# MLA attention in a two-branch decoder layer: q and k projected pair by pair inside the attention loop, four banks for the outputs, a VectorE reciprocal

## The chip, the cores and the metric

The kernel runs on the 8 NeuronCores of one Trainium2 chip. Each core computes 2 of the 16 sequences and there is no traffic between cores. The metric is the device time of the slowest core, in microseconds (us).

## The reference

One decoder layer on x of shape (16, 2048, 1024). The parts that matter here, cut short:

```python
h    = rmsnorm(x, norm_in_g)
proj = h @ w_in                     # cq 384, ckv 256, kr 32, gate_mla 512, then the GLA and merge parts
q    = rmsnorm(cq) @ w_uq           # 8 heads x (64 nope + 32 rope); rope on the last 32
k,v  = rmsnorm(ckv) @ w_ukv         # 8 heads x (64 k_nope + 64 v)
k_rope = rope(kr)                   # one for all heads
sc   = (q_nope.k_nope + q_rope.k_rope) * 96**-0.5, causal mask
o    = softmax(sc) @ v
y_a  = (o * silu(gate_mla)) @ w_mla_br
...                                 # GLA branch, merge, w_out, per-layer embeddings, final norm
```

## The kernel before

For each of its 2 sequences a core runs three passes one after the other: M (the MLA branch, `pass_M`), G (the GLA branch) and P (merge, output projection, embeddings, final norm). A pass ends in `S.flush()`, where each engine waits for all others. Only pass M is touched by the change.

All instructions are recorded by `S.add` in program order, each engine runs its own in that order, and the scheduler puts in semaphore waits by tags. Each PSUM bank has one tag `("ps", b)`. An instruction that reads a bank counts as its writer too, so that two readers of one bank follow each other. Dependent instructions on the same VectorE or ScalarE also wait through a semaphore.

Pass M goes over 4 groups `g` of 512 tokens:

1. Group start. The rope tables: a chain on VectorE on `scr` with two Sin on ScalarE. Then `proj` and `lowrank_norm` for cq (3 chunks) and ckv (2 chunks), with Square on ScalarE and a copy on VectorE out of each bank; a matmul with ones; the gate through Silu; and k_rope with 7 copies of it.
2. q and k of all 8 heads (lines 413 to 432 of the kernel). For each head 3 matmuls with `wuq`, 3 with `wuqs`, a copy of 64 rows to `qT` on ScalarE, and three VectorE operations of 32 rows for rope (cos product, sin product, sum). Then for each head 2 matmuls with `wkk` and a copy to `kT`, in turns on VectorE and ScalarE.
3. V for 4 token tiles: 2 matmuls, then a copy to `Ve` on VectorE and one to `Vo` on ScalarE.
4. Attention for 4 pairs of heads `i`. A pair begins with `stageM(g + 1, i)` if there is a next group: a load of 128 rows of x, their RMS statistics on ScalarE (Square, Ln, Exp), the product `hn` on VectorE, 8 transposes on TensorE into bank 0, and a copy to `hT`. Then come `nk` = 4(g+1) key tiles for two heads, so 8, 16, 24 and 32 steps in the four groups. Step n puts its scores into a bank of the ring `pj()`, takes Exp on ScalarE into one of three `pT` buffers, and multiplies by `tri` on VectorE on the diagonal. The product with V of step n-1 is issued on TensorE after the scores of step n. The first head adds up in bank 5, the second in bank 6. The columns of ones in `Ve` and `Vo` make half of the rows of the result the softmax sums.
5. End of a pair, called the normalizer here: 1/sum as exp(-ln(sum)), four ScalarE instructions of 64x512 (Ln, Exp for the first head, Ln, Exp for the second); two VectorE copies that move the halves to the rows where they are needed; a product with the gate `sg`; and two products with banks 5 and 6 into `uaT`.

The ring `pj()` is banks 1 to 4 in turn, for projections, q, k, V and scores alike. Bank 0 is for transposes.

Of the kernel before, what the change touches and what calls it, by code (L numbers as in the profile page):

```python
# [9 lines left out]
AF = mybir.ActivationFunctionType  # L10
ALU = mybir.AluOpType
# [15 lines left out]
class Sched:  # L27
# [12 lines left out]
        self.readers = {}  # L40

    def add(self, eng, fn, R=(), W=(), dma=False, stream=None):
        R = tuple(R) + tuple((r[0], r[1], h) for r in R if r == ("scr", 0) for h in ("a", "b"))
        W = tuple(W) + tuple((r[0], r[1], h) for r in W if r == ("scr", 0) for h in ("a", "b"))
        op = _Op()
        op.eng, op.fn, op.dma, op.inc, op.idx = eng, fn, dma, False, 0
        op.key = ("dma", stream) if dma else ("eng", eng)
        op.pos = len(self.ops)
        best = {}
        W = tuple(W) + tuple(r for r in R if isinstance(r, tuple) and r[0] == "ps" and r not in W)  # L50

        def dep(d, kind):
            if d is None or d is op:
                return
            if (not d.dma) and d.eng == eng and not dma:
                if eng == "tensor":
                    return
            cur = best.get(d.key)
            if cur is None or d.pos > cur.pos:
                best[d.key] = d  # L60

        for r in R:
            dep(self.last_w.get(r), "raw")
        for r in W:
            dep(self.last_w.get(r), "waw")
            for rd in self.readers.get(r, ()):
                dep(rd, "war")
        op.waits = list(best.values())
        for d in op.waits:
            d.inc = True  # L70
        for r in W:
            self.last_w[r] = op
            self.readers[r] = []
        for r in R:
            lst = self.readers.setdefault(r, [])
            for i, o in enumerate(lst):
                if o.key == op.key:
                    lst[i] = op
                    break
            else:  # L80
                lst.append(op)
        self.ops.append(op)
        return op
# [94 lines left out]
def build(debug=False, nseq=2, ng=4, passes="MGP", cut=99):  # L178
# [33 lines left out]
    with top:  # L212
# [6 lines left out]
        S = Sched(nc, top)  # L219
# [5 lines left out]
        uaT = sb(top, "uaT", [128, 4, SEQ], BF16)  # L225
# [39 lines left out]
        def pass_M(s):  # L265
            with contextlib.ExitStack() as st_:
                wM = sb(st_, "wM", [128, 8, 1152], BF16)
                wkr = sb(st_, "wkr", [128, 8, 192], BF16)
                wuq = sb(st_, "wuq", [128, 3, 768], BF16)
# [42 lines left out]
                for t in range(4):  # L312
                    stageM(0, t)
                r64 = slice(64, 96)
                pj_rot = [1, 2, 3, 4]
                pj_i = [0]

                def pj():
                    b = pj_rot[pj_i[0] % 4]
                    pj_i[0] += 1  # L320
                    return b

                for g in range(ng):
# [86 lines left out]
                    if cut == 4:  # L410
                        S.flush()
                        return
                    for h in range(8):
                        ba, bb = pj(), pj()
                        for c in range(3):
                            S.mm(ps[ba][0:96, :], wuq[:, c, 96 * h:96 * h + 96], cqn[:, c, :], c == 0, c == 2,
                                 ["wuq"] + CQN, [("ps", ba)])
                        for c in range(3):
                            S.mm(ps[bb][0:96, :], wuqs[:, c, 96 * h:96 * h + 96], cqn[:, c, :], c == 0, c == 2,
                                 ["wuqs"] + CQN, [("ps", bb)])  # L420
                        S.copy("scalar", qT[0:64, h, :], ps[ba][0:64, :], [("ps", ba)], [("qTn", h)])
                        S.tt("vector", scr[r64, 0, :], ps[ba][r64, :], cos2[r64, :], ALU.mult, [("ps", ba), "cos2"], [("scr", 0)])
                        S.tt("vector", scr[r64, 1, :], ps[bb][r64, :], sin2[r64, :], ALU.mult, [("ps", bb), "sin2"], [("scr", 1)])
                        S.tt("vector", qT[r64, h, :], scr[r64, 0, :], scr[r64, 1, :], ALU.add,
                             [("scr", 0), ("scr", 1)], [("qTr", h)])
                    for h in range(8):
                        b = pj()
                        for c in range(2):
                            S.mm(ps[b][0:64, :], wkk[:, c, 64 * h:64 * h + 64], ckvn[:, c, :], c == 0, c == 1,
                                 ["wkk"] + CKV, [("ps", b)])  # L430
                        S.copy("scalar" if h % 2 else "vector", kT[0:64, h, c0g:c0g + 512], ps[b][0:64, :],
                               [("ps", b)], [("kTn", h, g)])
                    for t in range(4):
                        T = g * 4 + t
                        b = pj()
# [7 lines left out]
                    if cut == 5:  # L443
                        S.flush()
                        return
                    nk = 4 * (g + 1)
                    for i in range(4):
                        hA, hB = 2 * i, 2 * i + 1
                        if g + 1 < ng:
                            stageM(g + 1, i)  # L450
                        steps = [(j, hh) for j in range(nk) for hh in (0, 1)]
                        pend = None
                        for n, (j, hh) in enumerate(steps):
                            h = hA if hh == 0 else hB
                            r = j - 4 * g
                            c0 = 128 * r if r > 0 else 0
                            gj = j // 4
                            b = pj()
                            slot = n % 3
                            S.mm(ps[b][:, c0:512], kT[0:96, h, j * 128:(j + 1) * 128], qT[0:96, h, c0:512], True, True,  # L460
                                 [("kTn", h, gj), ("kTr", h, gj), ("qTn", h), ("qTr", h)], [("ps", b)])
                            S.act(pT[slot][:, c0:512], ps[b][:, c0:512], AF.Exp, [("ps", b)], [("pT", slot)], scale=SCALE)
                            if r >= 0:
                                S.tt("vector", pT[slot][:, c0:c0 + 128], pT[slot][:, c0:c0 + 128], tri[:, 0, :], ALU.mult,
                                     [("pT", slot), "tri"], [("pT", slot)])
                            if pend is not None:
                                pend()
                            ob = 5 + hh
                            if hh == 0:
                                lhsT = Ve[:, j, i, :]  # L470
                                orow = slice(0, 128)
                                vr = [("Ve", j), "Vones"]
                            else:
                                lhsT = Vo[:, j, i, :]
                                orow = slice(0, 128)
                                vr = [("Vo", j), "Vones"]

                            def pend(ob=ob, orow=orow, c0=c0, lhsT=lhsT, slot=slot, j=j, vr=vr):
                                S.mm(ps[ob][orow, c0:512], lhsT, pT[slot][:, c0:512], j == 0, j == nk - 1,
                                     vr + [("pT", slot)], [("ps", ob)])  # L480
                        pend()
                        if cut == 6:
                            S.flush()
                            return
                        S.act(scr[64:128, 0, :], ps[5][64:128, :], AF.Ln, [("ps", 5)], [("scr", 0, "a")])
                        S.act(scr[64:128, 0, :], scr[64:128, 0, :], AF.Exp, [("scr", 0, "a")], [("scr", 0, "a")], scale=-1.0)
                        S.act(scr[0:64, 0, :], ps[6][0:64, :], AF.Ln, [("ps", 6)], [("scr", 0, "b")])
                        S.act(scr[0:64, 0, :], scr[0:64, 0, :], AF.Exp, [("scr", 0, "b")], [("scr", 0, "b")], scale=-1.0)
                        S.copy("vector", scr[0:64, 2, :], scr[64:128, 0, :], [("scr", 0, "a")], [("scr", 2)])
                        S.copy("vector", scr[64:128, 2, :], scr[0:64, 0, :], [("scr", 0, "b")], [("scr", 2)])  # L490
                        S.tt("vector", scr[:, 1, :], scr[:, 2, :], sg[:, i, :], ALU.mult, [("scr", 2), ("sg", i)], [("scr", 1)])
                        S.tt("vector", uaT[0:64, i, c0g:c0g + 512], ps[5][0:64, :], scr[0:64, 1, :], ALU.mult,
                             [("ps", 5), ("scr", 1)], [("uaT", i, g)])
                        S.tt("vector", uaT[64:128, i, c0g:c0g + 512], ps[6][64:128, :], scr[64:128, 1, :], ALU.mult,
                             [("ps", 6), ("scr", 1)], [("uaT", i, g)])
                if debug:
                    S.dma("sync", dbg_ua[s][:, :, 0:ng * 512], uaT[:, :, 0:ng * 512], [("uaT", i, g) for i in range(4) for g in range(ng)], ["dbg_ua"], "dbg")
                S.flush()
# [416 lines left out]
```

How the kernel before makes its waits and increments, by code:

```python
            def body(eng):  # L110
                seen = seen_all[engname]
                for op in per_eng[engname]:
                    for d in op.waits:
                        if seen.get(d.key, 0) < d.idx:
                            eng.wait_ge(sems[d.key], d.idx)
                            seen[d.key] = d.idx
                    ins = op.fn(eng)
                    if op.inc:
                        ins.then_inc(sems[op.key], 16 if op.dma else 1)
                for k, v in finals.items():
                    if seen.get(k, 0) < v:
                        eng.wait_ge(sems[k], v)
                        seen[k] = v
```

## Time and profile before

| | |
|---|---|
| time, median of 2 runs | 3383.87 us (3360.71 and 3407.02) |
| the profiled execution's own time | 3355.82 us |
| its span on the slowest core (core 2) | 3354.1 us |
| spans of the 8 cores | 3337.0 to 3354.1 us |
| mean granted TensorE clock, by core | 0.762 to 0.767 |
| busy share: TensorE, ScalarE, VectorE, GpSimd | 60%, 42%, 35%, 4% |

The busy shares are averages over three unlike passes, so no engine can be called the bound from them. They have to be read by pass, and within pass M by place: which wait ends last there. PE is TensorE, DVE is VectorE, ACT is ScalarE. In rows of a timeline, the bracket tells how long the engine stood idle before the instruction and what released it; "x3" means three instructions merged to one row.

### The profile page before, as it was taken

To read this page: it belongs to the slowest core of one execution; us is meant where nothing else is said; L and a number is where in the kernel's file an instruction comes from. 1 tells how busy PE (TensorE), PEld (TensorE's weight loads), DVE (VectorE), ACT (ScalarE), POOL (GpSimd) and SP (SyncE) were. 2 spreads that over 40 slices of the span, in tenths; PEclk is the share of its full clock that TensorE was granted. 3 is DMA by queue.
4 is the path that set the end of the run, shared out by engine and by line. 5 is a ranking of instruction groups with operands and counts; after the bars stand their busy time and mean duration, and the time that the engine had idled before them with its cause. 6 is when DMAs were issued, how large, how long until landed. Compare 5 with 4: busy or idle time off the path is not lost. (4 is left out here: it accounts for less than half of the span.)

```text
span 3354.1 us, 30773 instructions; the slowest of 8 cores (3337.0 to 3354.1 us)
## 1 busy us (share of the span) xinstructions
PE 1997.4 (60%) x8456; PEld 829.6 (25%) x8456; DVE 1167.7 (35%) x2016; ACT 1402.0 (42%) x2846; POOL 118.0 (4%) x134
## 2 busy tenths in 40 slices
PE   5566666366663756656455676673666637566564
PEld 2122121133321322222222221211333313222231
DVE  5444241233332233332354442412332232333323
ACT  3544546433332343342435445464333323433424
POOL 0000000000000100001000000000000001000010
PEclk9687788677775878778776777876777758787787
DMA  5000000460003010010050000004600030100100
GB/s 102 26 14 13 14 1 1 89 112 20 19 7 82 16 38 23 31 29 27 27 98 26 20 7 14 1 1 88 109 25 19 7 82 16 38 28 27 29 27 27
DMA packets 50054, 115.77 MB, mean 35 GB/s; under 512 B 7742, under 2 KB 20832, under 8 KB 49888
## 3 DMA queue, kind: packets, MB, share of 16 engines
q0 software_dynamic: 28768, 39.41, 7.9%
q1 hardware_dynamic: 21120, 74.40, 6.9%
q8 instruction: 73, 1.20, 0.2%
q14 instruction: 93, 0.76, 0.1%
HBM read 136.42 MB, written 16.78 MB: 46 GB/s over the span
## 5 line engine op out<-in xcount | busy, mean ns | idle before, releaser
L153 ACT ACTIVATE pT<-ps 128x512 bf16<-128x512 f32 (+3 forms) x640 | 335.7, 533 | 226.4 <-PE ps L140 195.8
L140 PE MATMUL ps<-qT,kT 96*128 96x512 bf16 (+3 forms) x640 | 272.6, 435 | 0.1
L153 ACT ACT_TABLE_LOAD x134 | 171.9, 1283 | 239.3 <-PE ps L140 99.6
L140 PE MATMUL ps<-hTP,wP 128*128 128x512 bf16 x1024 | 255.7, 395 | 7.5 <-DVE hTP L158 7.5
L161 DVE TENSOR_TENSOR pT<-pT,tri 128x128 bf16<-128x128 bf16 x256 | 57.8, 226 | 478.5 <-ACT pT L153 478.0
L153 ACT ACTIVATE junkP<-xtP 128x1024 bf16<-128x1024 f32 x96 | 101.2, 1054 | 246.5 <-DVE xtP L161 198.9
L140 PE MATMUL ps<-pT,Ve 128*128 128x512 bf16 (+1 forms) x320 | 131.8, 412 | 100.4 <-DVE pT L161 43.3
L140 PE MATMUL ps<-pT,Vo 128*128 128x512 bf16 (+1 forms) x320 | 131.3, 410 | 60.6 <-DVE pT L161 36.9
L143 PE MATMUL ps<-ident,hn 128*128 128x128 bf16 x256 | 32.4, 306 | 217.5 <-DVE hn L169 217.5
L140 PE MATMUL ps<-wpg,x1nT 128*128 128x512 bf16 x512 | 154.1, 467 | 0.0
L140 PE MATMUL ps<-hT,wM 128*128 128x512 bf16 x576 | 151.7, 428 | 3.0 <-DMA wM<-w_in 1.8
L140 PE MATMUL ps<-hTG,wG 128*128 128x512 bf16 x512 | 132.0, 420 | 23.1 <-DMA wG<-w_in 12.2
L140 PE MATMUL ps<-wo,mg 128*128 128x512 bf16 x512 | 128.4, 408 | 19.4 <-POOL mg L161 19.4
L140 PEld LDWEIGHTS ps<-hTP,wP 128*128 128x128 bf16 x1024 | 102.4, 101 | 137.1 <-issue 24.7
L140 PE MATMUL ps<-wG,hTG 128*128 128x256 bf16 (+1 forms) x512 | 132.4, 432 | 0.0
L140 PE MATMUL ps<-wpl,pTP 128*128 128x512 bf16 x128 | 57.8, 603 | 119.9 <-DVE pTP L158 119.9
L143 PE MATMUL ps<-ident,hnP 128*128 128x128 bf16 x256 | 25.1, 256 | 173.0 <-DVE hnP L169 172.8
L157 ACT CAST Sb<-Sf 64x512 bf16<-64x512 f32 x32 | 19.8, 618 | 206.2 <-DVE Sf L169 206.2
L161 POOL TENSOR_TENSOR mg<-t,t 128x512 bf16<-128x512 bf16 x64 | 73.7, 1151 | 770.8 <-DVE t L161 770.8
L143 PE MATMUL ps<-ident,hnG 128*128 128x128 bf16 x256 | 32.3, 305 | 112.5 <-DVE hnG L169 92.5
L161 DVE TENSOR_TENSOR t<-ps,sa 128x512 bf16<-128x512 f32 x64 | 44.3, 692 | 157.5 <-PE ps L140 107.0
L140 PEld LDWEIGHTS ps<-pT,Ve 128*128 128x128 bf16 x320 | 31.7, 99 | 269.8 <-issue 269.3
(158 smaller groups left out, 3264.8 us busy)
## 6 DMA issues: line engine op xcount, KB each, us to landing
xt<-x SPq DMA_DIRECT2D x32, 512.0 KB, 3.6
xtG<-x SPq DMA_DIRECT2D x32, 512.0 KB, 4.7
xtP<-x SPq DMA_DIRECT2D x32, 512.0 KB, 4.3
out<-ot SPq DMA_DIRECT2D x32, 512.0 KB, 2.9
wP<-w_in POOLq DMA_DIRECT2D x2, 4096.0 KB, 61.0
wG<-w_in POOLq DMA_DIRECT2D x2, 2048.0 KB, 27.3
wo<-w_out POOLq DMA_DIRECT2D x2, 2048.0 KB, 72.5
wpg<-w_pg POOLq DMA_DIRECT2D x2, 2048.0 KB, 82.9
```

The source lines that it names most:

```text
L140: return self.add("tensor", lambda e: e.matmul(out, lhsT=lhsT, rhs=rhs, start=start, stop=stop), R, W)
L143: return self.add("tensor", lambda e: e.transpose(out=out, in_=in_, identity=ident), R, W)
L153: return self.add("scalar", lambda e: e.activation(out=out, in_=in_, func=func, **kw), R, W)
L157: return self.add(eng, lambda e: e.copy(out=out, in_=in_), R, W)
L161: return self.add(eng, lambda e: e.tensor_tensor(out=out, in0=in0, in1=in1, op=op), R, W)
```

## The change

- The ring `pj()` has 3 banks (1 to 3) and no longer 4.
- q and k are projected for one pair of heads at a time, by a function `qk(i)`. `qk(0)` stands after V and before the attention loop; `qk(i + 1)` is issued inside pair i, in its step n = 3, after the product with V of step 2. For each head it is the same 8 matmuls. The copies to `qT` and `kT` are all on VectorE.
- The output banks are 4 and 5 for even pairs, 6 and 7 for odd pairs.
- The normalizer: in place of four ScalarE instructions and two VectorE copies there are two VectorE reciprocals of 64x512 that read the sums in PSUM and write the half of `scr` where they are needed. The three products stay.
- The tags of the two halves of `scr` are gone.

```diff
-                pj_rot = [1, 2, 3, 4]
+                pj_rot = [1, 2, 3]
...
-                    b = pj_rot[pj_i[0] % 4]
+                    b = pj_rot[pj_i[0] % 3]
...
-                    for h in range(8):
-                        ba, bb = pj(), pj()
...
-                        S.copy("scalar", qT[0:64, h, :], ps[ba][0:64, :], [("ps", ba)], [("qTn", h)])
...
-                    for h in range(8):
-                        b = pj()
...
-                        S.copy("scalar" if h % 2 else "vector", kT[0:64, h, c0g:c0g + 512], ps[b][0:64, :],
-                               [("ps", b)], [("kTn", h, g)])
+                    def qk(i):
+                        for h in (2 * i, 2 * i + 1):
+                            ba, bb = pj(), pj()
+                            for c in range(3):
+                                S.mm(ps[ba][0:96, :], wuq[:, c, 96 * h:96 * h + 96], cqn[:, c, :], c == 0, c == 2,
+                                     ["wuq"] + CQN, [("ps", ba)])
+                            for c in range(3):
+                                S.mm(ps[bb][0:96, :], wuqs[:, c, 96 * h:96 * h + 96], cqn[:, c, :], c == 0, c == 2,
+                                     ["wuqs"] + CQN, [("ps", bb)])
+                            S.copy("vector", qT[0:64, h, :], ps[ba][0:64, :], [("ps", ba)], [("qTn", h)])
+                            S.tt("vector", scr[r64, 0, :], ps[ba][r64, :], cos2[r64, :], ALU.mult, [("ps", ba), "cos2"], [("scr", 0)])
+                            S.tt("vector", scr[r64, 1, :], ps[bb][r64, :], sin2[r64, :], ALU.mult, [("ps", bb), "sin2"], [("scr", 1)])
+                            S.tt("vector", qT[r64, h, :], scr[r64, 0, :], scr[r64, 1, :], ALU.add,
+                                 [("scr", 0), ("scr", 1)], [("qTr", h)])
+                            b = pj()
+                            for c in range(2):
+                                S.mm(ps[b][0:64, :], wkk[:, c, 64 * h:64 * h + 64], ckvn[:, c, :], c == 0, c == 1,
+                                     ["wkk"] + CKV, [("ps", b)])
+                            S.copy("vector", kT[0:64, h, c0g:c0g + 512], ps[b][0:64, :], [("ps", b)], [("kTn", h, g)])
...
+                    qk(0)
                     for i in range(4):
                         hA, hB = 2 * i, 2 * i + 1
+                        obA = 4 if i % 2 == 0 else 6
+                        obB = obA + 1
...
+                            if n == 3 and i + 1 < 4:
+                                qk(i + 1)
                         pend()
...
-                        S.act(scr[64:128, 0, :], ps[5][64:128, :], AF.Ln, [("ps", 5)], [("scr", 0, "a")])
-                        S.act(scr[64:128, 0, :], scr[64:128, 0, :], AF.Exp, [("scr", 0, "a")], [("scr", 0, "a")], scale=-1.0)
-                        S.act(scr[0:64, 0, :], ps[6][0:64, :], AF.Ln, [("ps", 6)], [("scr", 0, "b")])
-                        S.act(scr[0:64, 0, :], scr[0:64, 0, :], AF.Exp, [("scr", 0, "b")], [("scr", 0, "b")], scale=-1.0)
-                        S.copy("vector", scr[0:64, 2, :], scr[64:128, 0, :], [("scr", 0, "a")], [("scr", 2)])
-                        S.copy("vector", scr[64:128, 2, :], scr[0:64, 0, :], [("scr", 0, "b")], [("scr", 2)])
-                        S.tt("vector", scr[:, 1, :], scr[:, 2, :], sg[:, i, :], ALU.mult, [("scr", 2), ("sg", i)], [("scr", 1)])
...
+                        S.recip(scr[0:64, 0, :], ps[obA][64:128, :], [("ps", obA)], [("scr", 0)])
+                        S.recip(scr[64:128, 0, :], ps[obB][0:64, :], [("ps", obB)], [("scr", 0)])
+                        S.tt("vector", scr[:, 2, :], scr[:, 0, :], sg[:, i, :], ALU.mult, [("scr", 0), ("sg", i)], [("scr", 2)])
```

## Rows read from the trace of the kernel before

**Rows 1.** The page: span, and TensorE's busy time, share and instructions.
```profile
span 3354.1 us, 30773 instructions; the slowest of 8 cores (3337.0 to 3354.1 us)
PE 1997.4 (60%) x8456; PEld 829.6 (25%) x8456; DVE 1167.7 (35%) x2016; ACT 1402.0 (42%) x2846; POOL 118.0 (4%) x134
```

**Rows 2.** Busy time by stretch: pass M of sequence 1 and 2 (clock behind POOL).
```profile
0.00:631.40 631.40, 386.36 (x1428) 132.66 (x1428) 247.82 (x484) 327.90 (x597) 5.93 (x11) 0.81 0.10 23
...
1678.00:2312.00 634.00, 397.71 (x1428) 134.30 (x1428) 247.66 (x481) 329.20 (x597) 6.88 (x9) 0.76 0.10 22
```

**Rows 3.** TensorE's waits in the first pass M: us in total, times, longest.
```profile
PE ps L143 <- DVE hn L169: 105.3, 16, 18.8
...
PE ps L140 <- DVE scr L161: 26.8, 32, 1.4
```

**Rows 4.** Timeline, end of pair 0 and start of pair 1 in group 1.
```profile
222.03 0.22 DVE L161 TENSOR_TENSOR pT<-pT,tri 128x128 bf16<-128x128 bf16 x1 [0.38 <-ACT pT L153]
222.16 0.59 ACT L153 ACTIVATE scr<-ps 64x512 f32<-64x512 f32 x1 [0.23 <-PE ps L140]
222.41 0.27 PE L140 MATMUL ps<-pT,Vo 128*128 128x128 bf16 x1 [0.34 <-DVE pT L161]
...
225.50 0.69 DVE L161 TENSOR_TENSOR scr<-scr,sg 128x512 f32<-128x512 f32 x1
...
227.81 1.28 DVE L169 SCALAR_TENSOR_TENSOR hn<-xt,stM,gin_bc 128x1024 bf16<-128x1024 f32 x1
...
229.25 1.01 PE L143 MATMUL ps<-ident,hn 128*128 128x128 bf16 x8 [6.57 <-DVE hn L169]
```

**Rows 5.** Timeline, group 2: q and k of eight heads, V, start of pair 0.
```profile
320.14 0.81 PE L140 MATMUL ps<-cqn,wuq 128*96 128x512 bf16 x3
...
322.06 1.50 DVE L158 COPY kT<-kT 32x512 bf16<-32x512 bf16 x7
...
323.48 0.68 DVE L161 TENSOR_TENSOR scr<-ps,cos 32x512 f32<-32x512 f32 x1
324.08 0.68 DVE L161 TENSOR_TENSOR scr<-ps,sin 32x512 f32<-32x512 f32 x1
...
324.87 0.68 DVE L161 TENSOR_TENSOR qT<-scr 32x512 bf16<-32x512 f32 x1
...
325.65 0.69 DVE L161 TENSOR_TENSOR scr<-ps,cos 32x512 f32<-32x512 f32 x1
...
344.22 1.72 DVE L158 CAST Ve<-ps 128x256 bf16<-128x256 f32 x4 [0.29 <-PE ps L140]
...
349.42 1.28 DVE L169 SCALAR_TENSOR_TENSOR hn<-xt,stM,gin_bc 128x1024 bf16<-128x1024 f32 x1 [3.48 <-ACT stM L153]
...
350.85 1.01 PE L143 MATMUL ps<-ident,hn 128*128 128x128 bf16 x8 [5.44 <-DVE hn L169]
```

**Rows 6.** Timeline, group 3: end of pair 0, start of pair 1, with no stageM.
```profile
536.59 0.23 DVE L161 TENSOR_TENSOR pT<-pT,tri 128x128 bf16<-128x128 bf16 x1 [0.62 <-ACT pT L153]
...
537.09 1.01 PE L140 MATMUL ps<-qT,kT 96*128 96x512 bf16 x2
...
541.58 0.58 PE L140 MATMUL ps<-pT,Ve 128*128 128x512 bf16 x1 [3.48 <-DVE uaT L161]
...
543.43 0.59 PE L140 MATMUL ps<-pT,Ve 128*128 128x512 bf16 x1
```

**Rows 7.** Timeline, start of group 2: what TensorE waits for.
```profile
302.18 1.89 DVE L158 COPY scr<-ps 128x512 f32<-128x512 f32 x3 [1.44 <-ACT sq L153]
302.22 1.56 PE L140 MATMUL ps<-sq,ones_bf 128*128 128x512 bf16 x3 [5.64 <-ACT sq L153]
```

**Rows 8.** Instruction groups by shape (busy us, mean ns), first 650 us: VectorE casts out of PSUM.
```profile
L158 DVE CAST kT<-ps 64x512 bf16<-64x512 f32 x16 | 10.6, 681 | 2.8 <-PE ps L140 2.7
...
L158 DVE CAST Ve<-ps 128x256 bf16<-128x256 f32 x16 | 6.8, 425 | 1.9 <-PE ps L140 1.8
```

More of the change, by code:

```diff
@@ L42, in add @@
     def add(self, eng, fn, R=(), W=(), dma=False, stream=None):
-        R = tuple(R) + tuple((r[0], r[1], h) for r in R if r == ("scr", 0) for h in ("a", "b"))
-        W = tuple(W) + tuple((r[0], r[1], h) for r in W if r == ("scr", 0) for h in ("a", "b"))
         op = _Op()
@@ L412, in pass_M @@
                         return
-                    for h in range(8):
-                        ba, bb = pj(), pj()
[L415 to L420, printed above, removed]
-                        S.copy("scalar", qT[0:64, h, :], ps[ba][0:64, :], [("ps", ba)], [("qTn", h)])
[L422 to L425, printed above, removed]
@@ L426, in pass_M @@
-                    for h in range(8):
-                        b = pj()
-                        for c in range(2):
-                            S.mm(ps[b][0:64, :], wkk[:, c, 64 * h:64 * h + 64], ckvn[:, c, :], c == 0, c == 1,
-                                 ["wkk"] + CKV, [("ps", b)])
-                        S.copy("scalar" if h % 2 else "vector", kT[0:64, h, c0g:c0g + 512], ps[b][0:64, :],
-                               [("ps", b)], [("kTn", h, g)])
+                    def qk(i):
[17 more added lines that the diff above has]
+                            S.copy("vector", kT[0:64, h, c0g:c0g + 512], ps[b][0:64, :], [("ps", b)], [("kTn", h, g)])
@@ L467, in pass_M @@
                                 pend()
-                            ob = 5 + hh
                             if hh == 0:
-                                lhsT = Ve[:, j, i, :]
-                                orow = slice(0, 128)
-                                vr = [("Ve", j), "Vones"]
-                            else:
[L474 to L479, printed above, removed]
+                                ob, lhsT, vr = obA, Ve[:, j, i, :], [("Ve", j), "Vones"]
+                            else:
+                                ob, lhsT, vr = obB, Vo[:, j, i, :], [("Vo", j), "Vones"]
@@ L480, in pend @@
+                            def pend(ob=ob, c0=c0, lhsT=lhsT, slot=slot, j=j, vr=vr):
+                                S.mm(ps[ob][:, c0:512], lhsT, pT[slot][:, c0:512], j == 0, j == nk - 1,
                                      vr + [("pT", slot)], [("ps", ob)])
+                            if n == 3 and i + 1 < 4:
+                                qk(i + 1)
                         pend()
-                        if cut == 6:
-                            S.flush()
-                            return
@@ L490, in pass_M @@
-                        S.copy("vector", scr[64:128, 2, :], scr[0:64, 0, :], [("scr", 0, "b")], [("scr", 2)])
-                        S.tt("vector", scr[:, 1, :], scr[:, 2, :], sg[:, i, :], ALU.mult, [("scr", 2), ("sg", i)], [("scr", 1)])
[L492 to L495, printed above, removed]
+                        S.recip(scr[0:64, 0, :], ps[obA][64:128, :], [("ps", obA)], [("scr", 0)])
@@ new lines, in pass_M @@
+                        S.recip(scr[64:128, 0, :], ps[obB][0:64, :], [("ps", obB)], [("scr", 0)])
+                        S.tt("vector", scr[:, 2, :], scr[:, 0, :], sg[:, i, :], ALU.mult, [("scr", 0), ("sg", i)], [("scr", 2)])
+                        S.tt("vector", uaT[0:64, i, c0g:c0g + 512], ps[obA][0:64, :], scr[0:64, 2, :], ALU.mult,
+                             [("ps", obA), ("scr", 2)], [("uaT", i, g)])
+                        S.tt("vector", uaT[64:128, i, c0g:c0g + 512], ps[obB][64:128, :], scr[64:128, 2, :], ALU.mult,
+                             [("ps", obB), ("scr", 2)], [("uaT", i, g)])
```

## The prediction, made before the changed kernel was run

> **What bounds the kernel now.** The page first [rows 1]: TensorE is busy 60% of the span, so waits matter as much as work. Then the busy times by stretch [rows 2]: the two M passes take 631 and 634 us, 38% of the span, with TensorE busy for 386 and 398 us. The other passes don't change. Then TensorE's waits in one pass M [rows 3]: 105.3 us of them are for `hn`, the VectorE product of `stageM`, and 26.8 us for rope operations that empty q's banks. TensorE runs in order, so the 8 transposes behind `hn` hold back the scores of the next pair. The reader should see what stands ahead of `hn` in VectorE's queue, in [rows 4]. After the last `tri` product (222.03 + 0.22) VectorE waits for Ln and Exp on ScalarE, does two copies and begins the gate product at 225.50; `hn` follows 2.31 us later and the transposes at 229.25, after 6.57 us of idle. That is VectorE's and ScalarE's chain, not TensorE's work.
>
> **Part 1, the normalizer.** Call X the time of one 64x512 reciprocal. No row shows a reciprocal. In the new order the first begins at about 222.27, behind the last `tri` product; the second needs the first (same tag on `scr`) and the matmul that ends at 222.68 [rows 4]. The gate product begins at 222.27 + 2X + 0.2 and not at 225.50, so it moves by D = 2X - 3.03. It saves time below X = 1.5 us. `hn` stands behind it in the same queue and moves as much; ScalarE isn't late there, since its statistics no longer stand behind Ln and Exp.
>
> Where D counts: pairs 0 to 2 of groups 0 to 2 (9 for a sequence), pair 3 of groups 0 to 2, where the VectorE rope chain of the next group follows and TensorE waits 5.64 us for what comes of it [rows 7] (3), and the end of the pass, where everyone waits (1). That is 13 for a sequence, 26 in all.
>
> The price of X. From below: a cast out of PSUM takes 0.681 us for 512 columns and 0.425 us for 256 [rows 8], so one pass over 512 columns costs 0.51 us and 0.17 us is fixed; X is at least 0.68. From above: a division is not one arithmetic step. The 24 bits of an fp32 mantissa, made at 4 bits a pass, take 6 passes, X = 0.17 + 6 x 0.51 = 3.2 us; at 3 bits a pass they take 8, X = 4.25 us. The bits a pass are my assumption; the price of a pass is the rows'. I take 6 passes, the repeated case nearer to the row of the single pass, and keep 0.68 and 4.25 for the bounds. With X = 3.2, D = 3.4 us and the term is 26 x 3.4 = +88 us.
>
> The rows of [rows 8] alone would put a reciprocal at the price of any streamed VectorE operation. [...]
>
> **Part 2, q and k by pair.** A head now costs five VectorE operations (copy, cos, sin, sum, k copy) where it had three or four. Spacing from start to start [rows 5]: cos to sin 0.60, sin to sum 0.79, sum to the next 0.78. The copy and the cos product read one bank, so 0.79 between them; the k copy is independent, 0.6 on each side (0.68 long, [rows 8]). A head takes 3.4 us and a pair 6.8 us, all on VectorE. Before, eight heads of q took 2.17 us each (323.48 to 325.65) and k's copies were shared out to two engines.
>
> Group 2 before: q starts at 320.14, transposes of pair 0 at 350.85 [rows 5]. After: V comes first, its four casts (0.43 us each) behind the kT copies that end at 323.56, to 325.3. `qk(0)` begins on VectorE at 325.7 (bank ring) and ends at 332.6. `hn` is then ready to run, since ScalarE did the statistics meanwhile (before, it stood idle 3.48 us for them), ends at 333.9, and the transposes start at 334.05: 16.8 us earlier. In group 3 there is no `stageM`, but scores of pair 0 wait for the same banks, and I take the same 16.8.
>
> The other three `qk` stand inside pairs. Let TensorE be ready for step 4. It issues 3 matmuls (0.81 us, [rows 5]); the first copy begins at 0.85. The scores of step 4 need the bank that the cos product of the second head frees: 0.85 + 3.4 + 0.79 + 0.69 + 0.05 = 5.8 us. Step 6 waits for the last k copy, 7.75 us, less two steps of its own. With TensorE at 1.2 GHz (two scores in 1.01 us, [rows 6]) the 16 matmuls alone take 6.85 us. I take 6.4 us for each. The exps stand still meanwhile: with three banks, six results have to pass through VectorE before scores can follow. So nothing is hidden; the block only moves. The ring also makes the matmul with ones wait for the first copy, 302.18 + 0.69 against 302.22 [rows 7]: +0.7 for a group.
>
> For each group: -16.8 + 0.7 + 3 x 6.4 = +3.1 us, times 8 = +25 us. If the cover of VectorE were gone elsewhere, its 6.8 us of a block is the bound.
>
> **Part 3, double output banks.** In groups 0 to 2 the transposes wait anyway, so they give nothing there. In group 3 the first product with V waited 3.48 us for `uaT` [rows 6]. Without it that matmul starts some 3.2 us earlier, at 538.4; ScalarE has lost the Ln and Exp that delayed the first exp. Six such borders: -19 us. But at two of the three in each sequence VectorE is still busy when `qk(i + 1)` comes: free at 536.87 + 2X + 0.2 + 2.27 = 545.7 for X = 3.2, while the first copy could start at 538.4 + 2 x 0.93 (half of 541.58 to 543.43) + 1.8 = 542.1. 3.6 us late, four times, +14. Term: -5 us. No stall is left in its place other than this one: the `xt` loads and their queue keep their order.
>
> **Sum.** +88 + 25 - 5 = +108 us on the profiled execution's 3355.8 us (span 3354.1 and 1.7 around it): 3464 us. The median of the two runs, 3383.9, is 28 us above that execution and the faster of them, 3360.7, is 5 above; I sum against the execution and allow for the rest in the range.
>
> **The rivals.**
> - Eight passes, X = 4.25: D = 5.47, 26 x 5.47 = 142; the border term is -19 + 4 x 5.7 = +4; with +25 it gives +171, 3527 us. [...]
> - One pass, X = 0.68: D = -1.67, times 26 = -43; borders -19; +25. That is -37, 3319 us (-1.1%), within 2%. For it: each VectorE operation in the trace streams at one price a column. It decides from X = 1.5 down. Against it: division is not made of one product. This is the one on the other side.
> - The blocks do hide, as an interleaving would: only the 16 matmuls at the fast clock count, about 3.5 us and not 6.4. Then part 2 is 8 x (-16.1 + 10.5) = -45 us, and with X = 3.2 the sum is +38, 3394 us (+1.1%). For it: ScalarE is busy for 52% of the pass [rows 2]. Against it: the ring has three banks and each result crosses one VectorE queue.
> - The clock: TensorE is at 1.2 GHz for parts of the attention (a mean of 0.81 and 0.76, [rows 2]). Longer idle at borders may keep it there for longer; a step then takes 0.93 us [rows 6]. I give this no sum, and 20 us in the range.
>
> **Chances.** Six passes or near it 0.45; eight 0.32; one pass 0.16; hidden blocks 0.07. What this kernel's measurement can tell from no change is about 2%, that is 3289 to 3423 us. The range leaves out the last two cases and takes in the first two with nearly 40 us on either side: 3425 to 3565, all of it slower. Slower by over 2%: 0.45 + 0.32 = 0.77. Within 2%: one pass without its best part, and hidden blocks, 0.19. Faster by over 2%: 0.04, one pass and a cheaper block together.
>
> **What would show it.** In the profile of the changed kernel: a row of reciprocals, x64, with its mean time (3200 ns; 681 would fell the forecast); TensorE's wait for `hn` grown from 105.3 us by about 12 x 3.4 in a pass, less 3 x 3.5 at pair 0; in step 4 of pairs 0 to 2 an idle ScalarE of some 5 us, released by scores that waited for a VectorE operation on `scr`; transposes of pair 0 in group 2 about 14 us after the k_rope matmuls and not 31; first product with V in group 3 without the wait for `uaT`; G and P unchanged at 1046 and 1042 us for a sequence. Wrong would make me above all X, then the block's 6.4 us.

## The result

The changed kernel is slower: its time is 1.045 times that of before, with a 95% interval of 1.040 to 1.050. It takes 3516 to 3520 us, the kernel before 3360 to 3364. In some executions of either kernel the cores of one die show a lower granted clock and take longer (0.70 and up to 3618 us in one of the changed kernel, where the other die has 0.745 and at most 3513); the times here and below are of the others, while the ratios still hold a few mildly lowered ones (of before up to 3410 us) and can come out lower than the times. The profiled execution took 3519.7 us, 164 us more than the 3355.8 of before. 3464 us were forecast, with a range of 3425 to 3565.

The page of the changed kernel, span, engines and the group of reciprocals (the columns are those of [rows 1]; a group has busy time, mean ns and idle before it):

```profile
span 3518.1 us, 30489 instructions; the slowest of 8 cores (3487.6 to 3518.1 us)
...
PE 2045.6 (58%) x8456; PEld 847.1 (24%) x8456; DVE 1416.8 (40%) x2112; ACT 1267.8 (36%) x2622; POOL 117.8 (3%) x134
...
L173 DVE RECIPROCAL scr<-ps 64x512 f32<-64x512 f32 x64 | 214.7, 3354 | 7.1 <-PE ps L138 2.1
```

VectorE is busy for 249 us more, ScalarE for 134 us less. 215 of the 249 us are 64 reciprocals of 3.35 us, so X = 3.35. Busy time by stretch, pass M of sequence 1, passes G and P, pass M of sequence 2, G and P (as [rows 2]):

```profile
0.00:715.70 715.70, 415.01 (x1428) 142.09 (x1428) 372.31 (x532) 260.37 (x485) 5.92 (x11) 0.75 0.09 20
715.70:1764.00 1048.30, 608.64 (x2800) 281.56 (x2800) 336.76 (x527) 373.31 (x826) 53.19 (x58) 0.75 0.18 42
1764.00:2478.00 714.00, 416.80 (x1428) 142.77 (x1428) 371.77 (x528) 260.87 (x485) 6.05 (x8) 0.72 0.09 20
2478.00:3518.10 1040.10, 605.12 (x2800) 280.68 (x2800) 336.00 (x526) 373.21 (x826) 52.69 (x58) 0.75 0.18 42
```

The time went to pass M: from the load of its norm gains to the load of those of pass G it takes 713.7 and 709.5 us, where it took 629.4 and 632.0 (+162 together). Passes G and P together took 1051.9 and 1041.0 us by the same loads, before 1046.8 and 1043.9: +2 us in all. In most profiles of the kernels below they take 2090 to 2100 us for both sequences, though no edit touches them, so the sum of the two M passes (1423 us here, 1261 before) is a sharper measure than the whole time and is given beside it.

TensorE's waits in the first M pass (as [rows 3]):

```profile
PE ps L141 <- DVE hn L167: 137.9, 16, 19.0
...
PE ps L138 <- ACT sq L151: 31.9, 8, 10.6
...
PE ps L138 <- DVE scr L159: 21.9, 26, 4.5
PE ps L138 <- DVE kT L156: 11.7, 21, 0.6
PE ps L138 <- ACT Vo L155: 10.8, 4, 2.7
```

The wait for `hn` grew from 105.3 to 137.9 us. The wait for `sq` at the start of a group, behind the rope chain on VectorE, grew from 19.1 to 31.9. Waits for `kT` (3.6 before) and for `Vo` (none before), that is for banks of the ring, are larger or new.

The border of pairs 0 and 1 in group 2 (a timeline, answering to [rows 4], which is of group 1):

```profile
411.59 0.23 DVE L159 TENSOR_TENSOR pT<-pT,tri 128x128 bf16<-128x128 bf16 x1 [0.28 <-ACT pT L151]
...
411.90 6.81 DVE L173 RECIPROCAL scr<-ps 64x512 f32<-64x512 f32 x2
411.96 0.26 PE L138 MATMUL ps<-pT,Vo 128*128 128x128 bf16 x1 [0.24 <-DVE pT L159]
...
418.82 0.69 DVE L159 TENSOR_TENSOR scr<-scr,sg 128x512 f32<-128x512 f32 x1
...
421.13 1.29 DVE L167 SCALAR_TENSOR_TENSOR hn<-xt,stM,gin_bc 128x1024 bf16<-128x1024 f32 x1
...
422.56 1.01 PE L141 MATMUL ps<-ident,hn 128*128 128x128 bf16 x8 [10.33 <-DVE hn L167]
```

From the end of the last `tri` product (411.82) to the gate product are 7.00 us; before they were 3.25. TensorE stands idle for 10.33 us and not for 6.57. V, `qk(0)` and the start of pair 0 in the same group (answering to [rows 5]):

```profile
367.48 1.77 PE L138 MATMUL ps<-wkv,ckvn 128*128 128x512 bf16 x6
...
371.94 1.01 PE L138 MATMUL ps<-wkv,ckvn 128*128 128x512 bf16 x2 [2.69 <-ACT Vo L155]
...
374.33 0.68 DVE L156 CAST qT<-ps 64x512 bf16<-64x512 f32 x1 [0.85 <-PE ps L138]
...
381.44 1.28 DVE L167 SCALAR_TENSOR_TENSOR hn<-xt,stM,gin_bc 128x1024 bf16<-128x1024 f32 x1
...
382.87 1.01 PE L141 MATMUL ps<-ident,hn 128*128 128x128 bf16 x8 [4.22 <-DVE hn L167]
```

15.4 us from the end of k_rope's matmuls to pair 0, where it was 30.7. Then the block inside pair 0:

```profile
387.38 1.48 PE L138 MATMUL ps<-cqn,wuq 128*96 128x512 bf16 x3
...
388.96 0.68 DVE L156 CAST qT<-ps 64x512 bf16<-64x512 f32 x1 [4.28 <-PE ps L138]
...
393.24 0.69 DVE L159 TENSOR_TENSOR scr<-ps,cos 32x512 f32<-32x512 f32 x1
...
394.07 0.38 PE L138 MATMUL ps<-qT,kT 96*128 96x512 bf16 x1 [0.80 <-DVE scr L159]
...
394.60 1.20 ACT L151 ACTIVATE pT<-ps 128x512 bf16<-128x512 f32 x2 [6.84 <-PE ps L138]
```

The scores of step 4 start 6.69 us after the block's first matmul, released by the cos product of the second head. ScalarE stands idle for 6.84 us, about as long as VectorE works at the block (7.07 us, from 388.96 to 396.03). So the block hides next to nothing. Its first three matmuls take 1.48 us at a granted clock of 0.55; the same three took 0.81 us at 1.00 in [rows 5].

### The profile page after: what moved, and what is told of

Its sections match the earlier page's. It is cut to its first block and busy times, and to the rows that moved or that the text cites. A ratio compares the mean times of both kernels' runs of the same rounds, so it can differ in the third digit from the quotient of the medians.

```text
span 3518.1 us, 30489 instructions; the slowest of 8 cores (3487.6 to 3518.1 us)
## 1 busy us (share of the span) xinstructions
PE 2045.6 (58%) x8456; PEld 847.1 (24%) x8456; DVE 1416.8 (40%) x2112; ACT 1267.8 (36%) x2622; POOL 117.8 (3%) x134
## 5 line engine op out<-in xcount | busy, mean ns | idle before, releaser
L173 DVE RECIPROCAL scr<-ps 64x512 f32<-64x512 f32 x64 | 214.7, 3354 | 7.1 <-PE ps L138 2.1
L167 DVE SCALAR_TENSOR_TENSOR qtT<-gqf,ebT 64x512 bf16<-64x512 f32 x32 | 21.8, 683 | 196.0 <-ACT ebT L151 196.0
```

The source lines that it names most:

```text
L167: return self.add(eng, lambda e: e.scalar_tensor_tensor(out=out, in0=in0, scalar=scalar, in1=in1, op0=op0, op1=op1), R, W)
L173: return self.add("vector", lambda e: e.reciprocal(out=out, in_=in_), R, W)
```

## The experiments

Four theories of where 164 us come from were open: the reciprocals by their place ahead of `hn`; the blocks; the ring of three; the clock. The first three have runs of their own; the clock has none. Ratios are to the kernel before.

**The reciprocals alone.**

```diff
+                        S.recip(scr[0:64, 0, :], ps[5][64:128, :], [("ps", 5)], [("scr", 0)])
+                        S.recip(scr[64:128, 0, :], ps[6][0:64, :], [("ps", 6)], [("scr", 0)])
...
```

> The kernel before with its normalizer alone changed to two VectorE reciprocals of 3.35 us (the duration in the changed kernel's trace); q and k in one block, banks 5 and 6, ring of four. Theory N (the reciprocals stand ahead of hn): the gate product moves by 2 x 3.35 - 3.03 = 3.67 us at 26 places, +95 us, and the six borders of group 3, where the first product with V waits for uaT, also move by 3.67, +22: 3473 us, ratio 1.035. Rival B (the q and k blocks cost most of the 164 us, the reciprocals hide behind them or elsewhere): at most +30 us, ratio under 1.01.

Measured: 3475 to 3482 us, ratio 1.029 (1.017 to 1.041). That is 115 to 120 us more (pass M +117), as theory N has it. Pairs 0 and 1 of group 2, from transposes to transposes, take 31.4 us each where they took 27.5 and 27.7. So nearly three quarters of the loss need nothing but the reciprocals. 21 of the 117 us arise at the six borders of group 3, where the product with V waits for `uaT`; the changed kernel has no such wait.

**The change without the reciprocals.** The normalizer of before in the changed kernel, with `obA` and `obB` for banks 5 and 6.

> The changed kernel with the normalizer of before (Ln and Exp on ScalarE and two VectorE copies), in the double output banks. Theory N: it loses 26 x 3.67 = 95 us and the 4 x 3.8 = 15 us by which VectorE came late to the block in group 3, and pays some 10 us for Ln and Exp ahead of the first exps: 3420 us, ratio 1.018. Rival B: within 40 us of the changed kernel, 3480 us or more. A third, that the blocks hide as they should: 3340 us, ratio under 1.

Measured: 3401 to 3410 us with a median of 3403, ratio 1.009 (1.005 to 1.013). Taking the reciprocals out gives back about 116 us (115 in pass M), 16 more than expected; some 41 us stay (46 in pass M). In the traces 68 of the 115 us lie at the 18 borders of groups 0 to 2 (3.8 each), 25 at the starts of groups 1 to 3 (4.2 each) and 8 in group 3.

**All blocks ahead of pair 0.**

```diff
-                    qk(0)
+                    for i in range(4):
+                        qk(i)
...
-                            if n == 3 and i + 1 < 4:
-                                qk(i + 1)
```

> The changed kernel with all four qk blocks ahead of pair 0, none inside a pair. In the changed kernel's trace a pair with a block is 12.1 us longer than the same pair before, 3.7 of it the normalizer, so a block inside a pair costs 8.4 us, where VectorE's work for one is 6.8. Theory C (a block inside a pair leaves TensorE idle and its clock at 1.2 GHz for the steps behind it, which one long block does not): 24 x 1.6 = 38 us less than the changed kernel, 3480 us. Rival O (a block inside a pair overlaps a little with attention and its cost is VectorE's alone): no gain, 3520 us or more.

Measured: 3486 to 3489 us, ratio 1.032 (1.025 to 1.039), 31 us less than the changed kernel (36 in pass M). Theory C forecast 38, and rival O, no gain, is out. The two traces, compared piece by piece over both M passes, show where the gain lies. Half of it, 15 us, is in group 3, where VectorE still works at the reciprocals when the block comes, and lets TensorE pass the border meanwhile:

```profile
605.51 0.26 PE L138 MATMUL ps<-pT,Vo 128*128 128x128 bf16 x1
605.63 6.81 DVE L173 RECIPROCAL scr<-ps 64x512 f32<-64x512 f32 x2 [0.27 <-PE ps L138]
...
607.12 0.59 PE L138 MATMUL ps<-pT,Ve 128*128 128x512 bf16 x1 [0.47 <-ACT pT L151]
...
609.35 1.42 PE L138 MATMUL ps<-cqn,wuq 128*96 128x512 bf16 x3
...
614.86 0.68 DVE L156 CAST qT<-ps 64x512 bf16<-64x512 f32 x1
...
620.17 0.61 PE L138 MATMUL ps<-qT,kT 96*128 96x512 bf16 x1
```

From this block's first matmul to the scores are 10.8 us and not 6.7, 4.1 us more, at four places.

The other half is spread over groups 0 to 2. A block there lengthens its pair by 7.8 us, while ahead of pair 0 each of the three further blocks costs 6.9. This doesn't need the reciprocals: without them (`interleave_ring3` below) a block lengthens a pair of groups 0 to 2 by 7.6 us on average. Nor do blocks and reciprocals make each other dearer there: pairs 0 to 2 of groups 0 to 2 grew by 206.4 us in the changed kernel, and by 68.2 with the reciprocals alone and 136.9 with the blocks alone. Ahead of pair 0 blocks follow each other at 7.0 us, VectorE's own time for one. Inside a pair VectorE must first wait for TensorE, whose first three matmuls take over 1.4 us in place of 0.8 in 19 of the 24 blocks of the changed kernel. So the lower clock theory C speaks of is there, but at the start of the block (0.55 for these three matmuls in the block above, 1.00 from there to the scores); that these 0.7 us are the whole difference was not tested by a run.

**The copies of q and k as before**, qT on ScalarE, kT in turns.

> The changed kernel with the copies as before: qT on ScalarE, kT in turns. Theory V (VectorE's five operations a head set the block's length): a block falls from 6.8 to about 5 us, 32 x 1.8 = 58 us less than the changed kernel, 3460 us. Rival T (TensorE's 16 matmuls at 1.2 GHz, 6.85 us, set it): under 15 us gained, 3505 us or more.

Measured: 3471 to 3473 us, ratio 1.031 (1.020 to 1.043), 47 us less than the changed kernel (55 in pass M). Theory V holds: VectorE's operations set most of the block's length. The gain is all inside the pairs, 2.2 us a block; `qk(0)` ahead of pair 0 gained nothing, though 32 blocks had been counted.

**The output banks alone** (banks 4 and 5, 6 and 7, ring of three, all else as before).

> The kernel before with nothing changed but the output banks (4 and 5, 6 and 7) and the ring of three. Theory P: six borders in group 3 lose their 3.2 us, the Ln and Exp ahead of the first exps give some of it back, and the ring costs 0.7 us a group: 3345 us, ratio 0.997. Rival R (a ring of three is what makes the changed kernel longer than its sum): 3390 us or more.

Measured: 3360 to 3369 us, ratio 1.000 (0.997 to 1.002). No change, 3345 was expected. What follows is read in the first pass M of its trace, at a granted clock of 0.82 (before 0.81). The first product with V of pair 1 in group 3:

```profile
547.87 0.58 PE L140 MATMUL ps<-pT,Ve 128*128 128x512 bf16 x1 [2.15 <-ACT pT L153]
```

It no longer waits for `uaT` (3.48 us in [rows 6]) but 2.15 us for an exp that stands behind Ln and Exp on ScalarE. The gain is 1.7 us a border (2.9 us between the last and the first product with V, before 4.6), 10 us over six borders. The ring of three takes it back: in group 2 the stretch up to k_rope is 0.8 us longer and q, k and V together 1.1, which is 15 us over 8 groups.

**q and k by pair alone**, with the ring of four and banks 5 and 6.

> The kernel before with q and k by pair inside the attention loop (copies on VectorE), but with its own normalizer, output banks 5 and 6 and the ring of four. Theory C (a block inside a pair costs 8 us, more than the 6.4 forecast, since attention behind it runs at the lower clock, while moving it out of the front saves only 15 for a group): 8 x (-15 + 24) less what the fourth bank gives back, 3405 us, ratio 1.013. Rival R (the ring of three is the cost): 3365 us or less. Rival H (the block hides): 3320 us or less.

Measured: 3380 to 3392 us, ratio 1.006 (1.004 to 1.008): some 25 us more than before (29 in pass M) and not 45. No rival either. The same with three banks:

```diff
-                pj_rot = [1, 2, 3, 4]
+                pj_rot = [1, 2, 3]
...
```

> interleave_only (q and k by pair, own normalizer, banks 5 and 6) with a ring of three instead of four. Measured so far: interleave_only +20 us on before, after_lnexp +40. Theory R (with three banks the scores of step 4 wait for the cos product of the second head, with four for the k copy before it, 1.1 to 1.4 us a block, and V and the front lose 1.5 to 2 a group): 24 x 1.2 + 8 x 1.7, some 40 us more than interleave_only, 3420 us, ratio 1.018. Rival D (the double banks and their interplay with the block cost the 20, not the ring): within 8 us of interleave_only, ratio 1.008 or less.

Measured: 3413 to 3416 us, ratio 1.016 (1.011 to 1.021), 53 us more than before (58 in pass M). The fourth bank was worth 21 to 36 us by the times and 29 by pass M, so theory R holds, though below its 40, and rival D with its 8 us is out. About two thirds of it lie in the 24 blocks, the rest in the starts of the groups and ahead of pair 0. With four banks the scores of step 4 follow the k copy of the first head, 5.3 us after the block's first matmul (342.97), where with three they start 6.7 us after it:

```profile
348.29 0.38 PE L140 MATMUL ps<-qT,kT 96*128 96x512 bf16 x1 [0.59 <-DVE kT L158]
```

**`hn` ahead of the reciprocals.** In the changed kernel the statistics and `hn` for the next pair are issued earlier:

```diff
+                            if n == 5 and i < 3 and g + 1 < ng:
+                                stageM(g + 1, i + 1, "S")
...
```

> The changed kernel, with the statistics and hn of the next stageM issued in step 5 of the pair before it, ahead of the reciprocals in VectorE's queue; the transposes stay where they are. Theory N (the reciprocals cost time because hn and so the transposes stand behind them): 18 borders lose about 10 us of idle, 12 of them give back 4.5 in the block where VectorE is late, and ScalarE's statistics cost 1.5 inside a pair: 95 us less than the changed kernel, 3425 us. Rival Q (VectorE's backlog only moves into the block, wherever hn stands): 3490 us or more.

Measured: 3395 to 3402 us, ratio 1.009 (1.007 to 1.011), 120 us less than the changed kernel, where 95 were expected. The reciprocals are all still there, as long as before, but TensorE passes them (group 2, border of pairs 1 and 2):

```profile
408.51 6.81 DVE L173 RECIPROCAL scr<-ps 64x512 f32<-64x512 f32 x2
...
408.69 1.06 PE L141 MATMUL ps<-ident,hn 128*128 128x128 bf16 x8
...
419.96 1.49 PE L138 MATMUL ps<-cqn,wuq 128*96 128x512 bf16 x3 [4.07 <-DVE scr L159]
```

The transposes begin 0.18 us after the reciprocals begin and not 10.66 us. The block then waits 4.07 us for VectorE, the part that moves and isn't won. So the place in the queue is what made TensorE wait. The 120 us are not the price of the reciprocals, though: the edit takes away the whole idle time at these borders, also the 6.5 us that stood there before any reciprocal. The same edit without reciprocals was not run in this kernel; the last two runs below make that comparison in another.

**One reciprocal of 128 rows.**

```diff
+                        S.copy("vector", scr[0:64, 0, :], ps[obA][64:128, :], [("ps", obA)], [("scr", 0)])
+                        S.copy("vector", scr[64:128, 0, :], ps[obB][0:64, :], [("ps", obB)], [("scr", 0)])
+                        S.recip(scr[:, 1, :], scr[:, 0, :], [("scr", 0)], [("scr", 1)])
```

> The changed kernel with one reciprocal of 128x512 in place of two of 64x512, behind two VectorE copies of the sums to one tile. Theory K (a reciprocal costs by its columns, whatever its partitions): two copies of 0.68 and one reciprocal of 3.35 in place of two, some 1.9 us less at 26 borders and 4 blocks, 57 us less than the changed kernel, 3462 us, ratio 1.030. Rival (it costs by its elements, 6.7 us for 128 rows): 26 x 1.5 us more, 3560 us.

Measured: 3455 to 3460 us, ratio 1.030 (1.024 to 1.035), 60 us less than the changed kernel. All reciprocals of this kernel (duration min, median and max in ns):

```profile
L173 DVE RECIPROCAL scr<-scr x32: 3353/3353/3354, 93.4 to 2402.6; 128x512 f32<-128x512 f32 x32
```

128 rows cost what 64 did, so the rival (by elements, 6.7 us) is out. That the price grows with the columns was not measured: every reciprocal here has 512.

**A version that beats both.** The kernel before, q and k in one block, Ln and Exp; double output banks; `hn` of the next `stageM` ahead of the normalizer (in step 5 of the pair before, for pair 0 behind ckv's norm); the rope tables made behind the two norms.

> The kernel before (q and k in one block, Ln and Exp) with double output banks, a ring of three, hn of the next stageM issued ahead of the normalizer (in step 5 of the pair before, for pair 0 behind ckv's norm), and the rope tables made behind the two norms and not ahead of them. If the waits for hn and for the rope chain are what pass M pays for: 18 borders x 4.5 us, 6 starts of pair 0 x 5.4, 6 starts of a group x 5 and the 12 of the banks, 156 us less than before, 3200 us, ratio 0.953. Rival (ScalarE and the lower clock take most of it back): 3290 us or more.

Measured: 3313 to 3316 us, ratio 0.987 (0.982 to 0.992). Faster, but by 47 us and not by 156: it is the rival's number, 3290 or more, that came true. The trace shows where a part of it went, and it is ScalarE's queue, as the rival has it, and not the clock. The gate's matmuls in group 2 wait 9.93 us, and 9.94 on core 5, whose granted clock was 0.76 as before:

```profile
311.84 3.57 PE L140 MATMUL ps<-hT,wM 128*128 128x512 bf16 x8 [9.93 <-ACT sg L153]
```

The Silu that should free their bank stands on ScalarE behind the two Sin, and these wait for the rope chain on VectorE. The wait had only been moved from the cq norm to the gate. With the Sin behind the Silu:

```diff
                         S.act(sg[:, c, :], ps[b][:], AF.Silu, [("ps", b)], [("sg", c)])
+                    S.act(sin2[r64, :], scr[r64, 1, :], AF.Sin, [("scr", 1), "cst"], ["sin2"],
+                          scale=cst[r64, C_ROPE + 1:C_ROPE + 2])
+                    S.act(cos2[r64, :], scr[r64, 2, :], AF.Sin, [("scr", 2)], ["cos2"], scale=TWO_PI)
```

> As staged_rope_lnexp, with the two Sin behind the four Silu on ScalarE (their arguments in two tiles, so that VectorE doesn't wait for the first). In staged_rope_lnexp's trace the gate's matmuls wait 10.3 us a group for a Silu behind the rope chain. If that was where its gain went: 8 x 5 to 9 us less, 3255 us, ratio 0.969. If not: 3310 us, 0.986 again.

Measured: 3228 to 3238 us, ratio 0.960 (0.957 to 0.964). 75 to 88 us less than the run before it, more than expected; pass M takes 569.6 and 565.5 us. Nearly all of the gain lies at the starts of the groups, up to the end of k_rope's matmuls (192 us for all eight, 277 in the run before). It isn't the Sin's alone: this edit also puts the statistics and `hn` for pair 0 ahead of the rope chain, where they stood behind it, and the two weren't run apart. The border of pairs 2 and 3 in group 2:

```profile
383.10 0.27 PE L140 MATMUL ps<-pT,Vo 128*128 128x128 bf16 x1 [0.46 <-DVE pT L161]
383.16 1.06 PE L143 MATMUL ps<-ident,hn 128*128 128x128 bf16 x8
...
386.91 0.58 PE L140 MATMUL ps<-pT,Ve 128*128 128x512 bf16 x1 [1.84 <-ACT pT L153]
```

3.8 us from the last product with V to the next, where at the same border before there were 9.4 (426.65 to 436.08). And with reciprocals in groups 1 to 3:

> As staged2_lnexp, with the two reciprocals of 64x512 for the normalizer in groups 1 to 3 (Ln and Exp in group 0, where each step has a diagonal). Here hn stands ahead of them and no q or k block behind them. Theory N (it is the place, not the reciprocal): ScalarE loses Ln and Exp ahead of the next exps, 18 borders x 1.5 us less, and the group start and the pass end pay 8 x 3.7: within 15 us of staged2_lnexp. Rival X (a reciprocal costs 7 us at its border wherever it stands): 18 x 6 us more, 3360 us.

Measured: 3231 to 3236 us, ratio 0.961 (0.957 to 0.964), the same. Rival X forecast 3360 and is out. Where `hn` stands ahead of them and no block behind them, 48 reciprocals of 3.35 us in place of Ln and Exp change nothing that can be measured. That is a balance and not a price of nothing: the starts of groups 2 and 3 are about 3 us longer each, and the pairs behind are shorter, where ScalarE no longer has Ln and Exp ahead of the first exps.

## Why the prediction was right

It was right in sign and range, 55 us low in its middle. It named both causes; it sized one of them well and put the other at half. Its steps, with pass M of the traces beside them:

- **The normalizer, forecast +88 us with X = 3.2.** Right in place and nearly in size. X is 3.35 us, 4.9 times a cast of the same size (3354 ns against the 681 of [rows 8]). The six assumed passes came near by luck: no run shows passes or bits, neither six nor eight of them, only the duration. D comes to 3.67 us by the formula and was 3.75 (7.00 less 3.25); 26 x 3.75 = 97 us. The reciprocals taken out of the changed kernel gave 115 in pass M: about these 97, some 8 in group 3 (16 by late blocks, less 8 because Ln and Exp no longer stand ahead of the first exps at the six borders), and 10 that stay unassigned.
- **q and k by pair, forecast +25 us.** Measured +53 us (`interleave_ring3`; +58 in pass M), and about half of that with four banks. This is the term that was mis-sized, and in it the step "I take 6.4 us for each": a block costs 7.6 us in the length of a pair, 24 x 1.2 = 28 us more. VectorE's own time was nearly right (7.1 us, forecast 6.8). Wrong was the time before it starts: "It issues 3 matmuls (0.81 us, [rows 5]); the first copy begins at 0.85" takes the 0.81 from a row at a granted clock of 1.00, while inside the pairs they mostly took some 1.48 us (at 0.55 in the block above), and the first copy began 1.58 us after the first matmul. So the scores of step 4 came after 6.7 us and not 5.8. The time saved ahead of pair 0 was 16.4 us a group and not 16.8, and the front paid 1.1 and not 0.7. The ring's 29 us lie inside these numbers and don't come on top; the forecast didn't ask what a fourth bank would save in the blocks.
- **The double banks, forecast -5 us.** The wait for `uaT` went as forecast: from the last to the first product with V are 1.6 us, before 4.6. The late blocks are 4.1 us late, forecast 3.6. The banks alone, in the kernel with blocks and Ln and Exp, gave 12 us (`after_lnexp` against `interleave_ring3`).
- **In the changed kernel's group 2** (first pass): front +5.1 us (forecast 3.4 + 0.7), q, k and V -15.3 (-16.8), pairs 0 to 2 +36.2 (+29.4), pair 3 +0.3, together +26 where +17 was forecast. The pairs hold most of what is missing.
- **A hit by two errors.** The wait for `hn` was forecast to reach about 136 us and is 137.9. But it grew at 9 borders and not 12, since behind pair 3 the delay shows as a wait for `sq`, and at pair 0 it shrank by 1.2 us each (5.44 to 4.22) and not by 3.5.
- **The rivals.** One pass (X = 0.68) and eight passes are out by the duration of the reciprocal, hidden blocks by the 6.84 us in which ScalarE stands idle. The one price a column that was to speak for one pass isn't in the trace of before either: there a VectorE copy of 64x512 fp32 within SBUF takes 422 ns, a cast of 64x512 out of PSUM 681. The clock got no sum: the mean over pass M fell from 0.81 and 0.76 to 0.75 and 0.72, and what the traces show of its price is the slow start of the blocks. No run holds the clock fixed, so this part is argued and not shown.

The parts add up: +115 (reciprocals taken out), +58 (q and k by pair with three banks) and -12 (output banks) make up the 162 us of pass M. They are steps of one path, from before over `interleave_ring3` and `after_lnexp` to the changed kernel, so the sum must close but for rounding. What speaks for the first is that the reciprocals alone, put into the kernel before, cost nearly the same, 117.

## What to carry to other kernels

Before an operation is moved or made longer, look at what stands behind it in its engine's queue: 64 reciprocals cost 117 us ahead of `hn`, and 48 of them behind it, in place of Ln and Exp and with no block to follow, changed nothing that can be measured. And take a duration from a row at the clock that will hold in the new place: three matmuls that took 0.81 us in a busy stretch took 1.48 inside the attention loop. Interleaving two stages hid next to nothing here, where one ring of banks feeds both and one engine empties it; count the results that must leave before the other stage may go on. And a wait taken away can come back one consumer later, as the rope chain did at the gate (9.93 us in group 2): follow each queue, ScalarE's too, to the next instruction that someone waits for.

## What the runs showed of the hardware

- A VectorE reciprocal of fp32 with 512 columns takes 3.35 us, the same for 64 rows out of PSUM (3354 ns, `after`) and for 128 rows out of SBUF (3353 ns, `after_recip128`). A cast of 64 rows and 512 columns out of PSUM takes 0.68 (681 ns, [rows 8]).
- VectorE operations of 512 columns that wait for the one before follow at 0.78 to 0.79 us from start to start, others at 0.60 to 0.72, with a duration of 0.67 to 0.69 in both cases (`after`, 388.96 to 396.03).
- TensorE's granted clock at a border of group 2 was 0.50 of full speed, both in the 10 us of idle of the changed kernel (412.2 to 422.6) and in the 6 us of before (372.0 to 378.3); the mean over pass M went from 0.81 and 0.76 to 0.75 and 0.72.
- Three matmuls of 512 columns took 0.81 us at a granted clock of 1.00 (`before`, 320.14) and 1.48 us at 0.55 (`after`, 387.38). From start to start such matmuls follow at 0.22 us in the first place and at 0.427 in the second (0.50 from 387.0 to 388.2). The traces give the clock as a share of full speed and not in GHz; 512 columns in 0.427 us are 1.2 a ns, and the 1.2 GHz of the prediction and of the theories is this, as an estimate with one column a cycle.
